# One fused decoder layer: another order, split over engines and other gate arithmetic for the convolved q and k blocks of its mLSTM stage

### What does the change do?

- Blocks alternate: n is head n//16, q or k by n%2, 512 tokens by n//2%8. One block is done in each pair, six ahead of the pair in the matmul, over all 64 pairs and without regard to head borders. Six matmul blocks (five convolved) stand ahead of the loop. TensorE waits for the two blocks that a pair needs.
- A q block is copied, convolved and passed through the silu for the core's own tiles only (256 of 512 columns).
- ScalarE copies the block from PSUM, saves each tile's last three columns (`tail`), and does the first tap with the bias (`taps`). GpSimd writes the halos (`halo`). VectorE keeps three taps and the silu's product. `Uh` is now two buffers of one block each.
- The output gate is `1 / (1 + exp(-o))`: exponential on ScalarE, add on GpSimd (`one_og`), reciprocal on VectorE over 256 columns.
- The denominator takes four one-column operations instead of five, with `Cn = -Ct` made once.
- `hn` and `mtok` (`stage_c`) come after the next block's taps, the silu of the block before after them.
- The q and k weights have two sets of buffers; those of heads 0 and 1 are all loaded at the start, those of heads 2 and 3 in pairs 18 and 34.

The diff, cut to its core (the kernel before stands above; lines taken out are shown only where they say something; of the two last loops the first is ScalarE's, the second VectorE's):

```diff
+        def halo(n):
+            h, wi, tb = blk(n)
+            tl, up = tail[wi][tb % 2], Uh[n % 2]
+            e.wait_ge(q_u.h, n + 1)
+            if tb == 0:
+                c = h_self.on(e.memset(tl[:, 0], 0.0))
+            else:
+                c = h_self.on(e.tensor_copy(out=tl[:, 0], in_=tail[wi][(tb - 1) % 2][:, 2]))
+            e.wait_ge(h_self.h, c)
+            for eo in range(1 + wi):
+                prev, cur = (fo, fe) if eo == 0 else (fe, fo)
+                h_self.on(e.tensor_scalar(out=htmp, in0=tl[:, 0:2, 1 - eo, :], scalar1=prev, scalar2=None, op0=ALU.mult))
+                c = h_self.on(e.tensor_scalar(out=up[:, :, eo, 0:3], in0=tl[:, 1:3, 1 - eo, :], scalar1=cur, scalar2=None, op0=ALU.mult))
+                e.wait_ge(h_self.h, c)
+                ins = e.tensor_tensor(out=up[:, :, eo, 0:3], in0=up[:, :, eo, 0:3], in1=htmp, op=ALU.add)
...
+        def one_og(j):
+            e.wait_ge(m_oe.h, j + 1)
+            m_os.on(e.tensor_scalar(out=og[j % 2], in0=og[j % 2], scalar1=1.0, scalar2=None, op0=ALU.add))
...
+        for j in range(64):
+            if j in (18, 34):
...
+                load_qk(h)
...
+                load_vo(h)
+            if j + LEAD - 1 < 64:
+                halo(j + LEAD - 1)
+            if j + 1 < 64:
+                one_og(j + 1)
...
-            if p == 0:
-                e.wait_ge(q_o.h, 16 * (h + 1))
+            if p % 2 == 0:
+                e.wait_ge(q_o.h, 16 * h + p + 2)
...
+        def taps(n):
...
+            e.wait_ge(q_mm.h, n + 1)
+            if n >= 2:
+                e.wait_ge(q_cv.h, n - 1)
+                e.wait_ge(q_o.h, n - 1)
...
+            a_self.on(e.copy(out=Uh[n % 2][:, :, 0:ne, 3:131], in_=ps[:, :, 0:ne, :]))
+            q_u.on(e.copy(out=tail[wi][tb % 2][:, 1:3], in_=ps[:, :, :, 125:128]))
+            q_t.on(e.activation(out=cacc2[n % 2][:, :, 0:ne, :], in_=ps[:, :, 0:ne, :], func=AF.Identity,
+                                scale=pp[:, PP_CW + cc * 4 + 3:PP_CW + cc * 4 + 4], bias=pp[:, PP_CB + cc:PP_CB + cc + 1]))
...
+        for h, p, j in order:
+            if j + LEAD - 1 < 64:
+                taps(j + LEAD - 1)
+            if j + 1 < 64:
+                stage_a(*order[j + 1])
             stage_b(h, p, j)
+            if j:
                 stage_b2(j - 1)
+            if j + LEAD - 2 < 64:
+                exp_qk(j + LEAD - 2)
...
-            c = v_self.on(e.tensor_tensor(out=s_[:, 0:1], in0=bank(4)[:, 256:257], in1=c_t, op=ALU.mult))
+            c = v_self.on(e.tensor_scalar(out=s_[:, 0:1], in0=bank(4)[:, 256:257], scalar1=c_t, scalar2=1.0, op0=ALU.mult, op1=ALU.max))
...
+        def stage_c(h, p, j):
+            s_ = scm[p % 2]
+            e.wait_ge(m_os.h, j + 1)
+            v_self.on(e.reciprocal(out=og[p % 2], in_=og[p % 2]))
+            e.wait_ge(m_hp.h, j + 1)
             e.wait_ge(m_rs.h, j + 1)
...
+        for h, p, j in order:
+            if j + 1 < 64:
+                stage_a(*order[j + 1])
             stage_b(h, p, j)
+            if j + LEAD - 1 < 64:
+                conv_qk(j + LEAD - 1)
+            stage_c(h, p, j)
+            if j + LEAD - 2 < 64:
+                silu_qk(j + LEAD - 2)
```

More of the change, by code:

```diff
@@ L257, in emit @@
     TA = Arena(big, T0, TOT)
[L258 to L262, removed]
+    Uh = [TA.take([128, 2, 2, 131], F32) for _ in range(2)]
+    tail = [[TA.take([128, 3, 2, 3], F32) for _ in range(2)] for _ in range(2)]
+    htmp = TA.take([128, 2, 3], F32)
+    Wqk = [[TA.take([128, 8, 128], BF16) for _ in range(2)] for _ in range(2)]
+    cacc2 = [TA.take([128, 2, 2, 128], F32) for _ in range(2)]
+    stt = [TA.take([128, 2, 2, 128], F32) for _ in range(2)]
     Wv = [TA.take([128, 8, 256], BF16) for _ in range(2)]
@@ L281, in emit @@
     SPt, As, Ct, Gd, tmpg, SPs = v3(SPt_f), v3(As_f), v3(Ct_f), v3(Gd_f), v3(tmpg_f), v3(SPs_f)
+    Cn = v3(TA.take([128, NT * 4], F32))
     bg = TA.take([128, 8], F32)
@@ L453, in stage_b2 @@
             m_tr.on(ins)
-        for n in range(16):
+        for n in range(LEAD):
             qk_mm(n)
[L457 to L461, removed]
+        order = list(pairs())
+        stage_a(*order[0])
+        for h, p, j in order:
+            if j + 1 < 64:
+                stage_a(*order[j + 1])
             stage_b(h, p, j)
-            if p >= 1:
+            if j:
                 stage_b2(j - 1)
[L465 to L468, removed]
+            if j + LEAD < 64:
+                qk_mm(j + LEAD)
+        stage_b2(63)
     def mlstm_act(e):
@@ L505, in stage_a @@
                 e.wait_ge(m_t.h, j - 1)
[L506 to L510, removed]
+            m_oe.on(e.activation(out=og[s], in_=bank(3)[:, 0:256], func=AF.Exp, scale=-1.0))
         def stage_b(h, p, j):
@@ L530, in stage_b2 @@
                           in_=bankb(6)[:, 0:256].rearrange("p (j t) -> p j t", j=2)))
[L532 to L539, removed]
+        taps(0)
+        for n in range(1, LEAD - 1):
+            taps(n)
+            exp_qk(n - 1)
+        order = list(pairs())
+        e.wait_ge(g_out.h, 3)
+        stage_a(*order[0])
+        for h, p, j in order:
[3 more added lines that the diff above has]
+                stage_a(*order[j + 1])
             stage_b(h, p, j)
-            if p >= 1:
+            if j:
                 stage_b2(j - 1)
[L543 to L548, removed]
+            if j + LEAD - 2 < 64:
+                exp_qk(j + LEAD - 2)
+        stage_b2(63)
     def mlstm_dve(e):
@@ L564, in conv_qk @@
         def conv_qk(n):
-            h, wi, tb = n // 16, n // 8 % 2, n % 8
+            h, wi, tb = blk(n)
             cc = h if wi == 0 else 4 + h
[L567 to L589, removed]
@@ L590, in conv_qk @@
-            e.wait_ge(v_self.h, c)
-            ca = cacc2[n % 2]
-            ub = Uh[:, 4 * tb:4 * tb + 4, :]
-            c = v_self.on(e.tensor_scalar(out=ca, in0=ub[:, :, 3:131], scalar1=pp[:, PP_CW + cc * 4 + 3:PP_CW + cc * 4 + 4],
-                                          scalar2=pp[:, PP_CB + cc:PP_CB + cc + 1], op0=ALU.mult, op1=ALU.add))
+            e.wait_ge(q_t.h, n + 1)
+            e.wait_ge(q_h.h, n + 1)
+            ub = Uh[n % 2].rearrange("p q e t -> p (q e) t") if wi else Uh[n % 2][:, :, 0, :]
```

118 lines of the change are left out of this document (71 added, 47 removed).

### What did one profiled run look like?

One profiled execution on the slowest core, in us unless ns is written; L12 is line 12 of the kernel. 1 busy time (PEld: TensorE's weight loads), 2 busy tenths in 40 slices (PEclk: granted clock), 3 DMA queues, 4 the chain that ended last, 5 costly groups with the idle time before them and its releaser, 6 DMA issues.

```text
span 3089.6 us, 49311 instructions; the slowest of 8 cores (3069.7 to 3089.6 us)
## 1 busy us (share of the span) xinstructions
PE 2295.2 (74%) x15802; PEld 1303.0 (42%) x15802; DVE 1137.4 (37%) x2868; ACT 1294.9 (42%) x3165; POOL 256.9 (8%) x267
## 2 busy tenths in 40 slices
PE   1244665656656479797979788888889966999997
PEld 1121333333335346464645555555534422444443
DVE  3346666666665423232323141414112223112115
ACT  3412444443436064746474747474721122220123
POOL 0000000000000100000000000000023201341340
PEclk9976777777769789898989898989899988999999
DMA  5321001001000310100101010000044235213102
GB/s 148 82 28 12 9 5 18 4 1 18 1 1 2 43 11 2 11 9 4 12 1 12 1 12 1 2 1 2 1 42 41 28 99 109 51 28 55 28 1 109
DMA packets 96810, 80.98 MB, mean 26 GB/s; under 512 B 69608, under 2 KB 78312, under 8 KB 96424
## 3 DMA queue, kind: packets, MB, share of 16 engines
q0 software_dynamic: 86288, 41.31, 10.9%
q1 hardware_dynamic: 10272, 36.51, 3.9%
HBM read 110.73 MB, written 8.39 MB: 39 GB/s over the span
## 4 chain that ended last, share of the span: by engine, by line
PE 55%; DVE 21%; issue 10%; ACT 9%; DMA 3%; DVEq 1%; ACTq 0%; POOL 0%; SPq 0%; POOLq 0%
PE psum L774 10%; PE psum L759 9%; PE psum L1151 7%; PE psum L968 7%; PE psum L1162 7%; DVE big L597 4%; PE psum L824 4%; PE psum L762 4%; PE psum L809 2%; DVE big L568 1%; DVE big L906 1%; DVE big L908 1%; DVE big L233 1%; ACT big L487 1%; ACT big L489 1%
## 5 line engine op out<-in xcount | busy, mean ns | idle before, releaser
L852 ACT ACTIVATE big<-psum 128x512 bf16<-128x512 f32 (+3 forms) x1280 | 603.0, 534 | 417.2 <-PE psum L762 356.5
L774 PE MATMUL psum<-big 128*128 128x129 bf16 x4352 | 416.6, 231 | 164.7 <-ACT big L852 162.3
L774 PEld LDWEIGHTS psum<-big 128*128 128x128 bf16 x4352 | 324.2, 103 | 370.5 <-issue 243.5
L759 PE MATMUL psum<-big 128*128 128x512 bf16 x1280 | 443.2, 400 | 0.0
L380 PE MATMUL psum<-big 128*128 128x512 bf16 x512 | 212.1, 589 | 152.1 <-DVE big L568 152.1
L901 DVE RECIPROCAL big<-psum 128x1 f32<-128x1 f32 x128 | 20.5, 160 | 634.6 <-PE psum L774 634.6
L1151 PE MATMUL psum<-big 128*128 128x512 bf16 x1024 | 223.5, 381 | 19.3 <-DMA big<-w 19.3
L1162 PE MATMUL psum<-big 128*128 128x512 bf16 x1024 | 223.4, 379 | 17.4 <-DVE big L1191 8.8
L968 PE MATMUL psum<-big 128*128 128x512 bf16 x1024 | 222.9, 381 | 6.3 <-DMA big<-w_in 6.3
L1173 ACT ACTIVATE big<-psum 128x512 f32<-128x512 f32 x128 | 76.5, 598 | 338.0 <-PE psum L1151 334.0
L1191 DVE TENSOR_TENSOR big<-psum,big 128x512 f32<-128x512 f32 x128 | 87.0, 690 | 354.4 <-PE psum L1162 354.4
(11 more groups left out here) (163 smaller groups left out, 2690.8 us busy)
## 6 DMA issues: line engine op xcount, KB each, us to landing
big<-xl SPq DMA_DIRECT2D x8, 2048.0 KB, 10.1
big<-w POOLq DMA_DIRECT2D x8, 2048.0 KB, 13.9
big<-w_in POOLq DMA_DIRECT2D x48, 256.0 KB, 5.3
big<-xl SPq DMA_DIRECT2D x16, 512.0 KB, 3.6
out<-big SPq DMA_DIRECT2D x16, 512.0 KB, 2.6
big<-w_in POOLq DMA_DIRECT2D x8, 512.0 KB, 11.7
big<-vb SPq DMA_DIRECT2D x5, 512.0 KB, 5.7
big<-w_a POOLq DMA_DIRECT2D x8, 256.0 KB, 5.9
```

Of the source, the lines that this page charges most:

```text
L759: ins = e.matmul(bank(bk), lhsT=KTx[:, i * 128:(i + 1) * 128], rhs=QTx[:, m * 512:(m + 1) * 512], start=True, stop=(not general))
L774: ins = e.matmul(oreg(a, u), lhsT=Pb[a][i % 2][:, u * 128:(u + 1) * 128], rhs=Vg[:, i, 0:129], start=(i == 0 and (u == 0 or (u == 3 and a ...
L852: t_e.on(e.activation(out=Pb[a][i % 2][:, c0:512], in_=bank(2 * (i % 2) + a)[:, c0:512], func=AF.Exp, scale=0.125))
```

### How long did it take before?

| | us |
|---|---|
| median of 3 runs | 3094.42 (3092.41 to 3096.39) |
| the profiled execution's own time | 3090.62 |
| its span, slowest core | 3089.6 |
| spans of the eight cores | 3069.7 to 3089.6 |
| mLSTM stage in that span | from 156.2 to 1012.1 |
| busy over the span: PE / DVE / ACT / POOL | 2295.2 / 1137.4 / 1294.9 / 256.9 |

### What was predicted before the run?

VectorE's in-order chain, idle included, was the limit. Stage: 22.9 + 36.4 + 59 x 8.4 + 5 x 5.6 + 4 + 1.1 = 588 us instead of 855.9; 3090.6 less 267.9, median 3.8 above: 2826 us, range 2730 to 2905.

### Did it help?

Faster: a run takes 9.2% less time than it did.

The changed kernel took 2809.45 to 2812.95 us in its undisturbed executions; the ratio to the kernel before is 0.9083 (95% interval 0.9065 to 0.9101). The forecast was 2826 us, its range 2730 to 2905. In some executions of most kernels one die or both ran at a lower granted clock and longer; these are left out of the ratios.

What follows compares the result with a forecast made beforehand.

Steps and rivals of the forecast that it cites:

- VectorE's own pair plus the halo's wait in k pairs: Main loop: VectorE's pair 8.34 us (k) and 7.84 (q); the halo makes k 8.83; 8.4 us a pair taken.
- The pair with its share of the loads: Main loop: 8.4 us a pair with a block, plus 4 us in all for two pairs' loads.
- the mid between the bounds: VectorE's 256-column reciprocal: 7 ns a column, 1.9 us, 1.85 by starts, between at most 0.48 and 2.7.
- Streaming: Rival: VectorE's reciprocal runs like any one-input operation, 0.4 us; pair 7.0 us, time 2742 us; chance 0.22.
- The Trainium skill's repeat count: VectorE's reciprocal: a repeat count of 8, read as 8 cycles a column, gives 2.3 us and 2852 us.
- The small operations: VectorE's pair: they lose one of five, 1.39 less 0.27 is 1.12 us.
- The halo's wait in k pairs: GpSimd's halo chain, 2.25 us for k, ends late: k pair 8.83 us over VectorE's 8.34; q hidden.
- the slower rival: GpSimd's halo chain makes the stage slower than before from 1.08 us a small operation; about 3245 us at 1.5; chance 0.04.
- The reading side by side: GpSimd's add and VectorE's taps block each other reading SBUF: up to 0.5 us a pair, 30 us; chance 0.05.
- the last rival: Two buffers make taps wait for silu two blocks earlier; no more cost unless ScalarE's 6.65 us passes VectorE's 8.4; no chance given.
- first blocks: Before the loop: five blocks 27.4 us and the first pair's values and state 9, together 36.4 us.
- The clock: TensorE in the loop: full clock taken, 5.6 us a pair; the rival at 1.2 GHz gave 3002 us, chance 0.07.

Runs made afterwards that it cites:

- e3: Changed kernel with GpSimd writing each halo in one operation (two for a k block) instead of four (seven), halo values not right: 2789.95 us.
- e10: Changed kernel with the block's copy (Uh) and accumulator (cacc2) three buffers deep instead of two: 2774.84 us.
- e7: Changed kernel with the halo's operations on VectorE ahead of the taps instead of on GpSimd: 2871.24 us.
- e5: Changed kernel with q convolved for all tiles again, 512 columns in every block: 2865.41 us.
- e1: Changed kernel with the output gate back in three ScalarE passes, without GpSimd's add and VectorE's reciprocal: 2768.63 us.
- e6: Changed kernel with blocks sixteen ahead instead of six, the later q and k weight loads moved to pairs 4 and 20: 2831.20 us.
- e2: Changed kernel with the wide reciprocal left out and nothing in its place, gate not the reference's: 2757.05 us.

### Why was the prediction right?

The step that carries it, VectorE's own pair plus the halo's wait in k pairs, is what the trace shows: e3 and e10 take the wait away, e7 and e5 load the engine, and the pair follows (8.07, 7.79, 9.33 and 9.16 us instead of 8.22, by the starts of `mtok`). That the sum landed within 10 us of the profiled execution is partly luck, because its terms erred to both sides:

- The pair with its share of the loads was 8.4 + 4 / 59 = 8.47 and is 8.22 us. By starts the reciprocal is 1.67 (410.01 to 411.68), not 1.85: the mid between the bounds was close, though no row spoke for it, and the unit price is (1746 - 164) / 255 = 6.2 ns a column, not 7 (1746 is the group's mean, 164 that of one column). Streaming would have been 0.4 us. The Trainium skill's repeat count (VectorE: DVE Perf Modes, the walkthrough of the pipeline in each mode), read as 8 cycles a column, gave an estimate of 2.3 us; the measurement, 1.75, decides against that reading.
- hn is 0.56, not 0.73: the operation takes 0.39 where it took 0.48 behind a wait. The small operations are 1.24 (406.72 to 407.96), not 1.12: two of them now read PSUM, at 213 and 218 ns, where the forms that I priced read SBUF at 154 and 160. I had taken one operation off and not asked what its successors read instead. Whether the memory alone does it stays open, since a tensor-tensor that read PSUM took 0.15 us.
- The halo's wait in k pairs was 0.49 by the sum and is 16.9 / 28 = 0.60. GpSimd's small operations take 0.19 to 0.31 us, around the 0.25 taken, and the k pair's chain 2.42 us (414.20 to 416.62) instead of 2.25; the turning point of 1.08 of the slower rival was far.
- The reading side by side had a chance of 0.05 and costs 0.06 us at most in a k pair (2.52 us beside the add, 2.46 without). The rule of the Trainium skill (SBUF — State Buffer, who interferes with whom), that each holds the other up for the whole instruction, is not seen here, nor under three times as many adds.
- ScalarE's copy waits for VectorE for 140.2 / 58 = 2.4 us a pair, so its own loop has slack, and it does not set the pair. But that the two buffers then cost nothing more than what is in the sum, as the last rival had it, is a step that failed: a third buffer alone gives 35 us (e10). The sum held the halo's wait in k pairs, and that was 16.9 us; with the buffer go also 2.6 of the 15.3 us for the halos of the first blocks and VectorE's waits for TensorE in the loop.
- The stretches around: gates 25.9 instead of 22.9 (the DMA share there is 1.14 instead of 0.92; that the four loads moved to this place do it, which I had at nothing, is not shown: with the same loads there VectorE waits 23.7 us for the gates' matmuls in the changed kernel, 20.1 in e1 and 18.4 in e6, and 20.7 before), first blocks 34.0 instead of 36.4, pairs without block 28.1 as forecast, later stages 2080.4 instead of 2077.5.
- The clock is a step that failed with little harm: I took 1.00 from 26 us of head 3, but the whole stretch of head 3 had 0.92, and 0.92 is what the loop has. In 22 of the 54 blocks that the timeline lists whole from 220 to 660 us the eight matmuls take 2.5 to 3.5 us instead of 1.89. The one from 407.17 us, which had waited 1.29 us for the first tap, takes 3.31 us at a granted clock of 0.56. It had room, since VectorE waits for TensorE 4.9 us in the whole loop (from 216 to 701 us); in e2 the wait for the first tap was 2.08 us and hung on the ring.

What the forecast did not ask is whether each part pays. The gate chain lengthens the one engine that sets the pair by 1.67 us and relieves ScalarE, which has slack: e1 shows it as a loss of 41 us inside a gain of 284.

### What carries over to other kernels?

Add up the engine that sets the period by starts, and then ask of each part of a change on its own whether it adds to that engine; a part that relieves an engine with slack is a loss inside a gain. When a cut from the limiting engine gives back less than its own length, follow who waits for whom around one period: here a copy waited for the last use of a buffer two blocks back, and a third buffer gave back 35 us with the long VectorE chain and 40 with the short one. An engine's slack does not make its waits free: ask what starts behind them on another engine, as the halo does here.

### What did the runs show of the hardware?

- A reciprocal of 256 fp32 columns on VectorE took 1746 ns, of one column 164; a scalar-tensor-tensor of 256 columns 386 to 487 ns in the changed kernel.
- GpSimd's tensor-scalar over 256 fp32 columns took 847 to 857 ns in the changed kernel, alone or beside VectorE's taps; one over 6 columns 309 to 315, an add of two tensors over 6 columns 197.
- The same six-column tensor-scalar on VectorE took 242 to 267 ns (e7), the add of two tensors 167 and a copy 327 where GpSimd took 188: neither engine is much faster at that size, so such work is better where there is idle time.
- A ScalarE pass over 768 columns took 0.84 us, over 512 0.63 and over 256 0.42: two passes in one instruction save 0.2 us.
